# Multiplying the gathered K rows on GpSimd instead of VectorE in a sparse-attention decode branch

**Profile.** One profiled execution on the slowest core, in us unless ns is written; L12 is line 12 of the kernel. 1 busy time (PEld: TensorE's weight loads), 2 busy tenths in 40 slices (PEclk: granted clock), 3 DMA queues, 4 the chain that ended last, 5 costly groups with the idle time before them and its releaser, 6 DMA issues.

```text
span 2181.0 us, 21546 instructions
## 1 busy us (share of the span) xinstructions
PE 1882.4 (86%) x8266; PEld 1066.9 (49%) x8266; DVE 912.2 (42%) x1691; ACT 465.1 (21%) x1200; POOL 321.7 (15%) x357
## 2 busy tenths in 40 slices
PE   7989997885777764687888699999989999998997
PEld 3545442343555543345554444444457777774443
DVE  3212123679788873989878301001122322220002
ACT  1122102342443342233232200001011111110001
POOL 0200001010101103454231044440000000000000
PEclk9999998997889885555555599999999999999999
DMA  4321043252222307555352565552032212212101
GB/s 123 131 89 39 1 156 112 77 181 78 97 88 107 148 1 223 171 174 174 108 153 63 199 175 176 176 174 72 0 120 83 78 40 77 75 42 68 58 14 44
DMA packets 95160, 227.02 MB, mean 104 GB/s; under 512 B 15432, under 2 KB 39120, under 8 KB 88880
## 3 DMA queue, kind: packets, MB, share of 16 engines
q0 software_dynamic: 29568, 119.09, 16.8%
q1 hardware_dynamic: 65090, 102.02, 14.7%
q10 hardware_dynamic: 400, 4.52, 0.8%
HBM read 211.52 MB, written 12.90 MB: 103 GB/s over the span
## 4 chain that ended last, share of the span: by engine, by line
PE 73%; DVE 14%; issue 7%; DMA 4%; ACT 1%; SPq 0%; DVEq 0%; ACTq 0%; POOL 0%; POOLq 0%
PE PS L587 12%; PE PS L1872 11%; PE PS L1781 10%; PE PS L1900 9%; PE PS L1874 6%; PE PS L686 4%; PE PS L1835 3%; PE PS L1242 3%; DVE mem L800 3%; PE PS L957 3%; PE PS L909 2%; DVE mem L1453 2%; DVE mem L1429 2%; DVE mem L1428 2%; PE PS L1548 2%
## 5 line engine op out<-in xcount | busy, mean ns | idle before, releaser
L587 PE MATMUL PS<-mem 128*128 128x512 f32 (+5 forms) x700 | 274.9, 549 | 9.1 <-DMA mem<-in_w_uq 7.9
L1872 PE MATMUL PS<-mem 128*128 128x376 f32 x704 | 234.8, 486 | 0.0
L1781 PE MATMUL PS<-mem 128*128 128x512 f32 (+1 forms) x480 | 222.8, 604 | 0.0
L587 PEld LDWEIGHTS PS<-mem 128*128 128x128 f32 (+1 forms) x700 | 121.8, 186 | 144.9 <-issue 131.6
L1900 PE MATMUL PS<-mem 128*128 128x512 f32 (+1 forms) x440 | 191.4, 597 | 1.3 <-DVE mem L2068 1.3
L1872 PEld LDWEIGHTS PS<-mem 128*128 128x128 f32 x704 | 132.4, 191 | 80.5 <-issue 2.6
L1280 PE MATMUL PS<-mem 128*128 128x64 f32 (+2 forms) x480 | 102.1, 381 | 77.9 <-ACT mem L1321 43.6
L1487 POOL DMA_INDIRECT mem<-in_cache_dsa_k,mem x128 | 128.1, 1001 | 255.7 <-DVE mem L1453 146.1
L1242 PE MATMUL PS<-mem 64*128 64x256 f32 (+9 forms) x224 | 155.2, 881 | 4.5 <-ACT mem L1359 3.4
L1487 POOL DMA_INDIRECT mem<-in_cache_dsa_v,mem x128 | 121.2, 947 | 222.2 <-PE PS L1548 167.8
L686 PE MATMUL PS<-mem 128*128 128x128 f32 (+1 forms) x840 | 125.0, 306 | 25.7 <-DMA mem<-in_cache_idx_k,mem 11.9
(11 more groups left out here) (277 smaller groups left out, 2092.2 us busy)
## 6 DMA issues: line engine op xcount, KB each, us to landing
mem<-in_w_in SPq DMA_DIRECT2D x10, 2048.0 KB, 8.5
mem<-tmp_q_b SPq DMA_DIRECT2D x64, 256.0 KB
mem<-in_w_ffn_g SPq DMA_DIRECT2D x11, 1024.0 KB, 5.3
mem<-in_w_ffn_u SPq DMA_DIRECT2D x11, 1024.0 KB, 5.3
mem<-in_w_ffn_d SPq DMA_DIRECT2D x10, 1024.0 KB, 5.1
mem<-in_w_o SPq DMA_DIRECT2D x2, 2048.0 KB, 9.4
mem<-in_x_prompt SPq DMA_DIRECT2D x6, 512.0 KB, 11.6
tmp_hT<-mem POOLq DMA_DIRECT2D x1, 2368.0 KB, 7.5
```

The lines of the kernel that those rows point to most:

```text
L587: ins = pe.matmul(PS[0:n, b[bank], out_at:out_at + width], left[:, k, cols], w[:, k, at:at + width], start=k == 0, stop=k == k_range - 1)
L1781: ins = pe.matmul(PS[0:TW[m], mix_bank(x), :], src[:, k, token_cols(m)], w[:, k, :], start=k == 0, stop=k == last_k)
L1872: pe.matmul(PS[:, b + j, 0:UP_A], w[:, k, :], h2T[:, k, 0:UP_A], start=k == 0, stop=k == KD - 1)
```

**Old kernel.**

| | before |
|---|---|
| median of 3 runs | 2184.2 us (2181.51 to 2187.84) |
| profiled execution | 2182.81 us, span 2181.0 us |
| PE (TensorE) busy | 1882.4 us, 86% |
| DVE (VectorE) busy | 912.2 us, 42% |
| ACT (ScalarE) busy | 465.1 us, 21% |
| POOL (GpSimd) busy | 321.7 us, 15% |
| granted TensorE clock, mean | 0.864 |

**Reference program.**

```python
def dsa_attend(q, q_pos, k_sel, v_sel, idx):
    s = jnp.einsum('bqhd,bqshd->bhqs', q, k_sel).astype(jnp.float32) * DSA_SCALE
    valid = idx <= q_pos[None, :, None]
    s = jnp.where(valid[:, None], s, NEG_INF)
    p = jax.nn.softmax(s, axis=-1).astype(v_sel.dtype)
    o = jnp.einsum('bhqs,bqshd->bqhd', p, v_sel)
```

**Patch.** GpSimd multiplies the gathered K rows with the query, in place in the row buffer, and VectorE only sums them. In GpSimd's program the product of query q-3 stands behind the gathers of query q; the last four follow the last K gather. A row buffer is now free for the next gather when VectorE's sum has read it, no longer when the product has. The copy of the next query but one (`q_wide`, two buffers) still waits for the product. The tile `prod` is left to the later stage alone.

```diff
         def score_rows(dve, q):
 
-            dve.wait_ge(sem(f"rows_in{q % 5}"), upto(f"rows_in{q % 5}", "k", q))
-            dve.wait_ge(sem(f"q_wide_in{q % 2}"), upto(f"q_wide_in{q % 2}", q))
-            dve.wait_ge(last.sem, last.value)
-            k = rows[:, q % 5, :].rearrange("p (f n) -> p f n", f=2)
-            dve.tensor_tensor(prod.rearrange("p (f n) -> p f n", f=2), k,
-                                     q_wide[:, q % 2, :].unsqueeze(1).to_broadcast([128, 2, 512]), ALU.mult).then_inc(
-                sem("k_used"), tick("k_used", q))
-            dve.wait_ge(last.sem, last.value)
-            dve.tensor_reduce(dots_k[:, :, q], prod.rearrange("p (a d) -> p a d", d=64), AX.X, ALU.add).then_inc(
+            dve.wait_ge(sem("k_used"), upto("k_used", q))
+            dve.tensor_reduce(dots_k[:, :, q], rows[:, q % 5, :].rearrange("p (a d) -> p a d", d=64), AX.X,
+                              ALU.add).then_inc(
                 sem("k_scored"), tick("k_scored", q))
...
                     if q >= 5 or name == "v":
-
-                        if q >= 5:
-                            gp.wait_ge(sem(f"{name}_used"), upto(f"{name}_used", q - 5))
-                        else:
-                            gp.wait_ge(sem("k_used"), upto("k_used", max(x for x in range(NS) if x % 5 == q)))
+                        used = "k_scored" if name == "k" or q < 5 else "v_used"
+                        gp.wait_ge(sem(used), upto(used, q - 5 if q >= 5 else max(x for x in range(NS) if x % 5 == q)))
                     for f in range(2):
                         gp.indirect_dma_start(rows[:, q % 5, 512 * f:512 * f + 512], None, pool_rows,
                                                      bass.IndirectOffsetOnAxis(ap=row_no[:, f, q:q + 1], axis=0)).then_inc(
                             sem(f"rows_in{q % 5}"), tick(f"rows_in{q % 5}", *((name, q) if f else ()), by=16))
+                    if name == "k":
+                        for p in [q - 3] if 3 <= q < NS - 1 else range(NS - 4, NS) if q == NS - 1 else []:
+                            weigh_rows(gp, p)
+
+        def weigh_rows(gp, q):
+
+            gp.wait_ge(sem(f"rows_in{q % 5}"), upto(f"rows_in{q % 5}", "k", q))
+            gp.wait_ge(sem(f"q_wide_in{q % 2}"), upto(f"q_wide_in{q % 2}", q))
+            k = rows[:, q % 5, :].rearrange("p (f n) -> p f n", f=2)
+            gp.tensor_tensor(k, k, q_wide[:, q % 2, :].unsqueeze(1).to_broadcast([128, 2, 512]), ALU.mult).then_inc(
+                sem("k_used"), tick("k_used", q))
```

**Predicted.** VectorE bounds most K-row stretches before, GpSimd the short-step ones after. Losses of +18, +15, +9 and a little, against some 28 us given back, sum to about +14 us: 2198 us, range 2175 to 2238.

**Effect.** Slower: a run takes 0.91% more time than it did.

| | before | changed |
|---|---|---|
| median, 4 runs each | 2185.03 us | 2204.58 us (2202.06 to 2207.98) |
| ratio | 1 | 1.0091, 95% interval 1.0069 to 1.0114 |
| span of the profiled execution | 2181.0 us | 2204.7 us |
| VectorE busy | 912.2 us | 856.8 us |
| GpSimd busy | 321.7 us | 470.2 us |

The account below looks back on a forecast made before the run.

Parts of the forecast that it names:

- GpSimd's period: K-row scoring: two gathers, gaps and a product cost GpSimd 4.9 to 5.1 us a query.
- What bounds the stage: K-row scoring: VectorE bounds most stretches before; GpSimd bounds the short-step ones after, at 5.0 us a query.
- The stage behind: After the K rows are scored: the V gathers and the following stage shift along; no size of its own.
- The guess of the product: GpSimd's product of one query's K rows: likely 2.45 us, twice VectorE's 1.23 us.
- the forecast's way to 2165 us: K-row scoring: with a GpSimd product near 1.5 us, a query costs it 3.9 us and losses shrink.
- Tile 0: K-row steps of the first tile: they become GpSimd's at 5.0 us, about +18 us.
- Branch B of tiles 1 and 2: Short K-row steps there become GpSimd's at 5.0 us: about +15 us in tile 1, +9 in tile 2.
- tile 3's "a little": Branch-B K-row steps of tile 3: a small loss from GpSimd's pace, given no number.
- Branch A: K-row steps at 5 to 6.2 us: give back up to 1.2 us a query, some 28 us over the tiles.
- The products made ahead: K-row scoring: two rows multiplied ahead by GpSimd hide little more; no number given.

**Why the kernel became slower, and where the forecast held.**

The forecast was 2198 us, with a range of 2175 to 2238, and slower as the likeliest outcome (0.56). The kernel took 2204.6 us against 2185.0.

The main cause, outright: GpSimd needs 4.77 us for a query (two gathers of 0.98 and 0.95 us, gaps of 0.5, a product of 2.35 us), and VectorE's next sum, with the masks and reciprocals of the prompt's steps behind it, waits for that. Where a step of before was shorter, it is now 4.77 us long: tile 0 went from 32.6 to 47.7 us, branch B of tiles 1 to 3 from 85.2 to 109.3 us, +39 us. Where VectorE was the slower, because it picks top keys beside the rows, shedding a 1.23 us product gave back 29.5 us (147.5 to 118.1). The indexer's stretches added 9 us. VectorE waited 118.5 us for the product. With the product cut to 2 of 1024 elements and all waits kept, the kernel took 2139.5 us instead of 2204.6: the length of the product is what turns a gain of 44 us (from 2183.1) into a loss of 20. It acts in two ways. It sets GpSimd's period, and outside the indexer's sums the longer steps cost some 10 us more than the relieved VectorE gives back. And it holds up VectorE's indexer sums, some 9 us.

- **What bounds the stage.** The forecast said VectorE before and GpSimd after wherever steps were short. Right: GpSimd is busy 43 of 48 us in tile 0, where VectorE was busy 27 of 33. The stage behind shifts along, as was said: from the last sum's start to the end it is 1001.9 us before and 1002.3 after.
- **GpSimd's period.** Put at 4.9 to 5.1 us with the product taken as twice VectorE's 1.23 us; measured 4.77 us, the product 2.37 us. The guess of the product, twice VectorE's, had no row of GpSimd's arithmetic behind it and came out 3% high; the forecast's way to 2165 us, a product near 1.5 us, did not happen. The Trainium skill (GPSIMD Engine Reference, 3.1 Elementwise) gives 4497 ns for a `tensor_tensor` on 2048 f32 elements; half of it, an estimate of 2.25 us, is 5% under this trace's 2.37 us.
- **The sum by stretches.** Tile 0: +18 forecast, +15.1 measured. Branch B of tiles 1 and 2: +15 and +9 forecast, +12.7 and +9.8 measured; tile 3's "a little" was +1.5. Branch A: -28 forecast, -29.5 measured. So far +14 against 15.1 + 24.1 - 29.5 = +9.7. Two of these fit better than their working: at the 4.2 us a row that the forecast read for tile 2, nine rows at 5.0 us give +7, not +9, and the steps of branch B really took 3.1 us in tile 1 and 3.3 us in tile 2 (24.9 and 26.8 us for eight), because the stretches read for them reached into other steps.
- **The missing term.** The forecast took VectorE's other operations at their old length. It had no term for the indexer, where GpSimd multiplies the two rows ahead while VectorE adds up scores. The indexer's operations with two inputs in SBUF went from 18.3 to 42.1 us, and the four gaps around them from 60.3 to 69.3 us. Not all 23.8 us count, since VectorE had idle time there. With GpSimd's products held back until those sums were done, the operations were at 18.3 us, the gaps at 59.2 us and the kernel at 2196.2 us. That is 8.4 us less by the medians and 8.8 us less by the traces' stage, out of 20; by the ratios to the runs beside it, it is about 5 us, with intervals that overlap. So some 9 us is the best reading of this term, and its size is less sure than that it is there. The total of 2198 us came within 7 us in part by luck: the stretches were put 4 us too high, and that stood in for part of the 10 us that had no term (+9.0 around the indexer, +1.0 ahead of the first sum).
- **The products made ahead.** Said to hide little. Losing those made during the indexer's sums cost 1.2 us in branch A. Those made during branch A shorten the first steps of branch B: its 24 steps took 109.3 us, where 24 of 4.77 us would be 114.5. That is about 5 us, more than the forecast's "little".
- **The release of the buffers.** With both operations on VectorE, in place, and the buffers free only after the sum, the kernel took 2183.15 us against 2183.14: five buffers hide the later release, and the product in place on VectorE costs nothing that these runs can show.
- **TensorE's clock.** It is granted at 0.50, the lower of its two levels (1.2 GHz), in every one of the stretches shown, before and after; it explains no difference within them.

**What to carry to other kernels.**

Before work is moved off a full engine, work out the period of the engine that takes it (its own issues included) and hold it against each stretch's step, not against its idle share: GpSimd was 15% busy over the span, and yet two gathers and a product were longer than the mean step of tile 0 and of branch B, where 35 of the 64 rows are. If the sequence of the engine relieved waits for the result, every step becomes the longer of the two periods, and only stretches where the relieved engine was the slower one gain. Then ask what else the relieved engine does beside the moved work: an operation there with both inputs in SBUF can be held until GpSimd's product ends (10 of 28 were here), so such stretches should be kept free of it.

**What the runs showed of the hardware.**

- Beside GpSimd's `tensor_tensor` on SBUF, most of VectorE's operations with two inputs in SBUF did not merely slow down, they waited for its end: 0.16 us became 2.31 us beside a product of 2.35 us. The ten lengthened `scalar_tensor_tensor` ended 0.29 us (256 elements a partition), 0.43 us (384) or 0.56 to 0.58 us (512 and 528) behind the end of a product, whether they had started in it or up to 0.7 us ahead of it. The chain of waits of the changed kernel has one (0.76 us alone) that took 5.95 us:

```profile
1166.34 5.95 DVE mem L1394
```

and GpSimd's timeline there has two products back to back, 4.66 us long:

```profile
1167.05 4.66 POOL L1490 TENSOR_TENSOR mem<-mem 128x1024 f32<-128x1024 f32 x2
```

  It got no turn between these two, and ended 0.6 us behind the second. That is not always so. Right behind it, one that started 0.18 us ahead of the next product kept its length, and that product took 2.79 us instead of 2.36:

```profile
1172.41 0.77 DVE mem L1394
```

```profile
1172.59 2.79 POOL L1490 TENSOR_TENSOR mem<-mem 128x1024 f32<-128x1024 f32 x1 [0.89 <-DMA mem<-tmp_q_b]
```

  The next one (1173.65 to 1175.94) did get a turn between two products (the first ended at 1175.38), and the second of them took 2.81 us. What decides who goes first stays open: another `scalar_tensor_tensor`, too, started 0.18 us ahead of its product (1161.32 and 1161.50), and that one was held, for 3.11 us. The Trainium skill (GPSIMD Engine Reference, 8. Key points) says that GpSimd shares its SBUF interfaces with VectorE, with contention for VectorE instructions with two SBUF inputs; the trace agrees, and shows its size.
- VectorE's operations with one SBUF input beside the same products kept their length: the sum 1222 ns before and after (seven sums lay wholly inside a product), and the top-key search on 516 elements 699 ns in both. So did the mask, which reads one input from PSUM and one from SBUF (679 and 677 ns).
- GpSimd's products pay little: they had a median of 2358 ns, and 2811 ns at most in the changed kernel, against 2385 ns at most where they ran apart from the indexer's sums. Its gathers pay too. In the kernel before, where VectorE multiplies, the times of a K gather's issue (least, median, most, in ns) are

```profile
L1487 POOL DMA_INDIRECT mem<-in_cache_dsa_k,mem x128: 942/947/1973, 835.6 to 1137.5; - x128
```

  The 38 of them that overlap a two-input operation of VectorE took 1.13 us in the mean; the other 90 took 0.95 us at most.
